# A hybrid RG-LRU and attention block on eight cores: the RG-LRU input projections move into a stage of their own with other PSUM banks

## The chip, the cores and the metric

One Trainium2 chip, eight NeuronCores. Every core runs the same program on one of the eight batch rows (4096 tokens of 1024 channels); nothing passes between cores. The metric is the device time in microseconds of the slowest core.

The engines of a core are TensorE (PE in the profile; its weight loads are PEld), VectorE (DVE), ScalarE (ACT), GpSimd (POOL) and SyncE (SP), which here only issues transfers. Each works through its own list of instructions in order, and they wait for one another by semaphores.

## What is computed

```python
h = rms_norm(x, pre_norm_g[l])
proj = h @ w_in[l]
rnn_x, rnn_gate, q, k, v, attn_gate, merge_logits = jnp.split(proj, SPLIT_POINTS, axis=-1)

c = causal_depthwise_conv(rnn_x, conv_w[l], conv_b[l])          # 4 taps
y_rnn = rg_lru(c, w_rg_a[l], b_rg_a[l], w_rg_x[l], b_rg_x[l], lru_lambda[l])
br_rnn = (y_rnn * jax.nn.silu(rnn_gate)) @ w_rnn_out[l]
...
y_attn = sliding_window_sink_attention(qh, kh, vh, attn_sinks[l])
br_attn = (y_attn * jax.nn.silu(attn_gate)) @ w_attn_out[l]

g_rnn, g_attn = jnp.split(jax.nn.sigmoid(merge_logits + b_gate[l]), N_BRANCH, axis=-1)
out = (g_rnn * br_rnn + g_attn * br_attn) @ w_out[l]
x = x + rms_norm(out, post_norm_g[l])
```

`rg_lru` computes two gates r and i by block-diagonal products with c, a = exp(-8 r softplus(-lambda)), u = sqrt(1 - a²) · (i · c), and the recurrence h[t] = a[t] h[t-1] + u[t].

## The kernel before

A core takes its 4096 tokens in eight chunks of 512 (`TC`). A chunk passes through four stages: R, the RG-LRU branch; A, attention; M, output projections and merge; O, the last projection with norm and residual. `hT` holds the normalised input of the chunk, transposed. Channels lie in eight groups c of 128.

**The stage R** is a software pipeline over c, written by `R_iter(k)`. One call issues, in this order:

- `R1(k+2)`: the piece of weights for group k+2, then on PE (line 414) eight matmuls into bank `pbase` (called X(c) below: rnn_x) and eight into `pbase + 1` (G(c): rnn_gate). ACT copies X out of PSUM (line 422, into `xr`), POOL does three small steps (420, 425, 427), the last of which is the first tap of the convolution.
- for even k the pair k-1, k: `R3a`, on ACT the square roots (481), which need another activation table; `R3b`, on POOL u (488), on DVE the scan (491), on POOL the state copy (495), on DVE the product `ygr` (497).
- `R2(k+1)`: ACT casts the convolution's result (444); PE makes the two gate products, one matmul each (447, 450; R/I(c) below), into `pbase + 2` and `pbase + 3`; ACT does two tanh, the exp and the tanh of G (453, 457, 461, 468); POOL squares a (465); DVE makes w (471) and tmp2 (474). Line 474 is the last reader of bank G(c).
- `R1b(k+2)`: the three other taps of the convolution on DVE (436).

`pbase` is 0 for even c and 4 for odd c, so all eight banks are in use: X in 0 and 4, G in 1 and 5, R/I in 2, 3, 6 and 7. X(c) and G(c) of group k+2 reuse the banks of group k.

**Between chunks** R begins while O ends. O's matmuls (716) fill the banks two by two; DVE reads them out in order of the banks (741, twice four). Then follow in program order `R_iter(-2)`, `R_iter(-1)`, and `O_b2`: DVE adds the residual (757, four times), SP stores each result (759) and reloads the two `xres` buffers (749).

**Weights** come by SP into two slots `wslot` (line 338), one piece per group in R. `load_piece` for piece n also issues piece n+1, which must wait until PE is through with the slot's old piece. So the issues of the pieces stand in SP's list at the places where the stages were written, among O's stores.

**At the start** the f32 weights are cast to bf16 in DRAM by transfers from POOL's queue: first those of groups 0 and 1, then `late_casts_1` (groups 2 to 7, and attention), then `late_casts_2` (all else, and the load of `gpost` on SP), which stands after `R_iter(-1)`.

**The stage A** starts with projections into banks 0 and 1 in turn (line 522); ACT takes the first two out to `qT` (529).

Of the kernel before, what the change touches and what calls it, by code (L numbers as in the profile page):

```python
# [185 lines left out]
def build_program(nch=NCH, last_stages="FRAMO", ndma=24, debug=False):  # L186
# [217 lines left out]
    def R1(c):  # L404
        par, gb, pbase = R_tiles(c)
        ws = load_piece(wR[c], 256)
        xr_ = xr[par]
# [10 lines left out]
        S.op("pe", mm(0, pbase), reads=[("wslot", ws), "hT"], writes=[btok(pbase)])  # L418
        S.op("pe", mm(128, pbase + 1), reads=[("wslot", ws), "hT"], writes=[btok(pbase + 1)])
# [21 lines left out]
    def R2(c):  # L441
        par, gb, pbase = R_tiles(c)
# [450 lines left out]
```

How the kernel before makes its waits and increments, by code:

```python
            def run(e, handle):  # L114
                seen = {}
                cnt = [0]
                class _P:
                    def matmul(self_, *a, **k):
                        cnt[0] += 1
                        return handle.matmul(*a, **k)
                    def transpose(self_, *a, **k):
                        cnt[0] += 1
                        return handle.transpose(*a, **k)
                proxy = _P()
                for o in per_eng[e]:
                    need = {}
                    for d in o.deps:
                        p = ops[d]
                        if not p.signal:
                            continue
                        if (not p.dma) and p.eng == "pe" and e == "pe" and not o.dma:
                            continue
                        if p.semval > need.get(p.semid, 0):
                            need[p.semid] = p.semval
                    for sid, v in need.items():
                        if seen.get(sid, 0) >= v:
                            continue
                        seen[sid] = v
                        handle.wait_ge(sems[sid], v)
                    if e == "pe" and self.count_pe:
                        n0 = cnt[0]
                        ins = o.fn(proxy)
                        self.pe_map.append((o.tag, n0, cnt[0]))
                    else:
                        ins = o.fn(handle)
                    if o.signal:
                        ins.then_inc(sems[o.semid], 16 if o.dma else 1)
```

## Time and profile before

| | |
|---|---|
| time, median of 2 runs | 2379.09 us (2378.19 to 2379.99) |
| the profiled execution's own time | 2377.22 us |
| its span on the slowest core (core 4) | 2375.6 us; the eight cores 2367.5 to 2375.6 |
| busy: PE, DVE, ACT, POOL | 1505.3, 1193.4, 855.0, 469.8 us |
| mean granted TensorE clock | 0.805 of full speed |
| X and G matmuls, line 414 | 1024, 287.4 us busy, 391.2 us idle before them |
| gate products, line 447 | 64 |
| scan, line 491 | 64, 82.0 us busy, 229.0 us idle before them |

How to read the rows further down: a row of the timeline gives start, duration (of all xN instructions together), engine, line, what is written from what, and in brackets how long the engine had been idle and what released it. SPq is SyncE's list; its rows are issues of transfers. All eight chunks show the same pattern to within about a microsecond, apart from the first, which begins while the casts run.

### The profile page before, as it was taken

How to read it: one execution, taken by the hardware profiler on the slowest of the kernel's cores; microseconds unless marked ns; L12 is line 12 of the kernel's file. 1: busy time of each engine (PE TensorE's matmuls, PEld its weight loads, DVE VectorE, ACT ScalarE, POOL GpSimd, SP SyncE). 2: the span in 40 equal slices, each digit the busy share in tenths (PEclk: the TensorE clock that was granted, in tenths of full speed). 3: DMA queues.
4: the chain of work that ended last, by engine and by line, in shares of the span. 5: the costliest groups of instructions: out<-in, count | busy, mean ns of one | idle time of the engine just before them, and what ended most of it. 6: DMA issues, size and time to landing. Idle time of an engine off the chain costs nothing.

```text
span 2375.6 us, 25874 instructions; the slowest of 8 cores (2367.5 to 2375.6 us)
## 1 busy us (share of the span) xinstructions
PE 1505.3 (63%) x7616; PEld 658.2 (28%) x7616; DVE 1193.4 (50%) x1715; ACT 855.0 (36%) x1397; POOL 469.8 (20%) x606
## 2 busy tenths in 40 slices
PE   2004678557694577847685576946776576946776
PEld 1001233223241233312342233412332232412332
DVE  2003584455815575355834567254844558155742
ACT  2004441354324542344313542254413543245411
POOL 1003201250013301241012500142012500133001
PEclk9557778877798787977798777977788787987878
DMA  9994211321123211131122212232213211232112
GB/s 144 114 133 113 74 63 53 107 76 59 54 80 98 82 61 57 63 126 65 63 80 88 73 53 71 65 120 80 65 45 103 88 58 54 80 98 82 43 45 80
DMA packets 153482, 187.45 MB, mean 79 GB/s; under 512 B 4432, under 2 KB 135632, under 8 KB 148432
## 3 DMA queue, kind: packets, MB, share of 16 engines
q1 hardware_dynamic: 152128, 164.82, 21.4%
q0 software_dynamic: 1216, 20.97, 7.1%
q8 instruction: 64, 1.05, 0.2%
q14 instruction: 74, 0.61, 0.1%
HBM read 189.97 MB, written 30.93 MB: 93 GB/s over the span
## 4 chain that ended last, share of the span: by engine, by line
PE 39%; DVE 29%; issue 9%; ACT 6%; another core or an unknown queue 6%; DMA 5%; POOL 4%; DVEq 1%; SPq 1%; ACTq 0%; POOLq 0%
PE ps L658 8%; DVE G L632 8%; DVE G L583 7%; PE ps L522 7%; PE ps L695 5%; PE ps L716 5%; PE ps L414 5%; PE ps L667 4%; DVE G L436 3%; DVE G L491 2%; DMA xres<-x 2%; POOL G L488 2%; DVE G L633 2%; DMA wslot<-scrR 2%
## 5 line engine op out<-in xcount | busy, mean ns | idle before, releaser
L414 PE MATMUL ps<-hT,wslot 128*128 128x512 bf16 x1024 | 287.4, 437 | 391.2 <-DMA wslot<-scrR 260.6
L522 PE MATMUL ps<-hT,wslot 128*128 128x512 bf16 x1280 | 347.4, 434 | 26.0 <-ACT qT L529 26.0
L414 PEld LDWEIGHTS ps<-hT,wslot 128*128 128x128 bf16 x1024 | 107.2, 108 | 561.0 <-issue 480.7
L583 DVE SCALAR_TENSOR_TENSOR G<-dmask_sb,ps 128x256 f32<-128x256 f32 (+1 forms) x624 | 219.9, 369 | 55.8 <-ACT G L587 8.1
L658 PE MATMUL ps<-hT,wslot 128*128 128x512 bf16 x1024 | 246.6, 397 | 0.0
L587 ACT ACTIVATE G<-G 128x512 bf16<-128x512 f32 (+1 forms) x320 | 173.1, 544 | 149.8 <-DVE G L583 147.1
L577 PE MATMUL ps<-qT,kbuf 64*128 64x512 bf16 (+1 forms) x320 | 127.5, 426 | 150.5 <-DVE G L583 150.4
L632 DVE RECIPROCAL G<-G 128x512 f32<-128x512 f32 x64 | 214.6, 3353 | 6.6
L491 DVE TENSOR_TENSOR_SCAN G<-G,hstate 128x512 f32<-128x512 f32 x64 | 82.0, 1282 | 229.0 <-POOL G L488 229.0
L522 PEld LDWEIGHTS ps<-hT,wslot 128*128 128x128 bf16 x1280 | 135.0, 109 | 216.1 <-issue 114.4
L695 PE MATMUL ps<-yga,wao 128*128 128x512 bf16 x512 | 133.1, 407 | 94.2 <-DVE yga L637 94.2
L675 ACT ACTIVATE G<-ps,dc 128x512 f32<-128x512 f32 x64 | 44.0, 687 | 410.2 <-PE ps L658 344.9
L436 DVE SCALAR_TENSOR_TENSOR G<-xr,pv,G 128x512 f32<-128x512 f32 x192 | 158.3, 825 | 22.4 <-POOL xr L420 8.2
L682 DVE SCALAR_TENSOR_TENSOR G<-G,ps 128x512 f32<-128x512 f32 x64 | 44.0, 687 | 249.9 <-PE ps L667 249.9
L704 POOL TENSOR_TENSOR mrg<-G 128x512 bf16<-128x512 f32 x64 | 81.1, 1267 | 433.5 <-DVE G L701 433.5
L658 PEld LDWEIGHTS ps<-hT,wslot 128*128 128x128 bf16 x1024 | 103.7, 102 | 133.6 <-issue 24.6
L422 ACT ACTIVATE xr<-ps 128x512 f32<-128x512 f32 x64 | 38.4, 600 | 272.7 <-PE ps L414 272.6
L667 PE MATMUL ps<-ygr,wro 128*128 128x512 bf16 x512 | 121.0, 379 | 0.0
L716 PE MATMUL ps<-wo,mrg 128*128 128x512 bf16 x512 | 115.1, 387 | 6.8 <-ACT hT L393 4.2
L558 DVE SCALAR_TENSOR_TENSOR G<-G,ps 128x512 f32<-128x512 f32 x64 | 43.9, 686 | 146.8 <-ACT G L555 105.1
L471 DVE SCALAR_TENSOR_TENSOR G<-G 128x512 f32<-128x512 f32 x64 | 44.1, 689 | 131.0 <-ACT G L457 131.0
L465 POOL TENSOR_TENSOR G<-G 128x512 f32<-128x512 f32 x64 | 80.3, 1254 | 101.8 <-ACT G L461 75.6
(88 smaller groups left out, 1923.5 us busy)
## 6 DMA issues: line engine op xcount, KB each, us to landing
wslot<-scrA SPq DMA_DIRECT2D x32, 1408.0 KB, 6.0
wslot<-scrR SPq DMA_DIRECT2D x64, 512.0 KB, 4.0
wslot<-scrM SPq DMA_DIRECT2D x64, 512.0 KB, 4.0
xt<-x SPq DMA_DIRECT2D x32, 512.0 KB, 8.4
xres<-x SPq DMA_DIRECT2D x32, 512.0 KB, 5.6
out<-G SPq DMA_DIRECT2D x32, 512.0 KB, 3.4
scrA<-wA POOLq DMA_DIRECT2D x1, 5632.0 KB, 83.2
scrM<-wM POOLq DMA_DIRECT2D x1, 4096.0 KB, 113.3
```

What stands on the lines that cost most here:

```text
L414: ins = e.matmul(bank(b), lhsT=wslot[ws][:, d, col0:col0 + 128], rhs=hT[:, d, :], start=(d == 0), stop=(d == 7))
L436: S.op("dve", (lambda c=c, xr_=xr_, cv=cv, k=k: lambda e: e.scalar_tensor_tensor(out=g32(cv), in0=xr_[:, k:k + TC], scalar=pv[:, PV_CW + c ...
L491: S.op("dve", (lambda c=c, a_=a_, u_=u_, y_=y_: lambda e: e.tensor_tensor_scan(out=g32(y_), data0=g32(a_), data1=g32(u_), initial=hstate[: ...
L522: ins = e.matmul(bank(b), lhsT=wslot[ws][:, d, col0:col0 + 128], rhs=hT[:, d, :], start=(d == 0), stop=(d == 7))
L577: S.op("pe", (lambda kb=kb, pr=pr, q0=q0, w_=w_, sbk=sbk, kb_=kb_: lambda e: e.matmul(bank(sbk)[:, 0:2 * w_], lhsT=kb_[pr, kb * 128:(kb + ...
L583: S.op("dve", (lambda j=j, head=head, w_=w_, sbk=sbk, sci=sci, msk=msk: lambda e: e.scalar_tensor_tensor(out=g32(sci)[:, j * w_:(j + 1) * ...
L587: S.op("act", (lambda kb=kb, ph=ph, w_=w_, sci=sci: lambda e: e.activation(out=gbf(PT0 + kb)[:, ph * 512:ph * 512 + 2 * w_], in_=g32(sci)[ ...
L632: S.op("dve", lambda e: e.reciprocal(out=g32(A_DS), in_=g32(A_DS)), reads=[("G", A_DS)], writes=[("G", A_DS)])
L658: ins = e.matmul(bank(b), lhsT=wslot[ws][:, d, col0:col0 + 128], rhs=hT[:, d, :], start=(d == 0), stop=(d == 7))
L667: ins = e.matmul(bank(b), lhsT=wt[:, c, m * 128:(m + 1) * 128], rhs=src[:, c, :], start=(c == 0), stop=(c == 7))
L695: ins = e.matmul(bank(b), lhsT=wt[:, c, m * 128:(m + 1) * 128], rhs=src[:, c, :], start=(c == 0), stop=(c == 7))
L716: ins = e.matmul(bank(pbase + hf), lhsT=mrg[:, m, tt * 128:(tt + 1) * 128], rhs=wo[:, m, hf * 512:(hf + 1) * 512], start=(m == 0), stop=(m ...
```

## The change

`R1` loses its matmuls to a new stage `R0(c)`, which loads the piece and writes X(c) and G(c). `R_iter(k)` calls `R0(k+3)` first, so the projections run three groups ahead of the scans and not two. The convolution `R1b(k+2)` moves from the end of `R_iter(k)` to directly behind `R1(k+2)`, ahead of the pair's scans and of `R2`. The banks are new: G(c) in bank c mod 3, X(c) in 3 or 4, R/I in 5 and 6 for every group; bank 7 is not used in R. A call `R_iter(-3)` is added in front, at the start and between chunks. `late_casts_2` moves up to `late_casts_1`.

```diff
-    def R1(c):
-        par, gb, pbase = R_tiles(c)
+    def RB_G(c):
+        return c % 3
+
+    def RB_X(c):
+        return 3 + (c % 2)
+    RB_R, RB_I = 5, 6
+
+    def R0(c):
         ws = load_piece(wR[c], 256)
...
-        S.op("pe", mm(0, pbase), reads=[("wslot", ws), "hT"], writes=[btok(pbase)])
-        S.op("pe", mm(128, pbase + 1), reads=[("wslot", ws), "hT"], writes=[btok(pbase + 1)])
+        S.op("pe", mm(0, RB_X(c)), reads=[("wslot", ws), "hT"], writes=[btok(RB_X(c))])
+        S.op("pe", mm(128, RB_G(c)), reads=[("wslot", ws), "hT"], writes=[btok(RB_G(c))])
+
+    def R1(c):
+        par, gb, _pb = R_tiles(c)
+        pbase = RB_X(c)
...
     def R2(c):
-        par, gb, pbase = R_tiles(c)
+        par, gb, _pb = R_tiles(c)
+        pb1, pb2, pb3 = RB_G(c), RB_R, RB_I
...
     def R_iter(k):
+        if 0 <= k + 3 < 8:
+            ph("R0(%d)" % (k + 3), R0, k + 3)
         if 0 <= k + 2 < 8:
             ph("R1(%d)" % (k + 2), R1, k + 2)
+            ph("R1b(%d)" % (k + 2), R1b, k + 2)
         if k % 2 == 0:
...
         if 0 <= k + 1 < 8:
             ph("R2(%d)" % (k + 1), R2, k + 1)
-        if 0 <= k + 2 < 8:
-            ph("R1b(%d)" % (k + 2), R1b, k + 2)
 
     ph("Fpre", F_pre, 0)
     late_casts_1()
+    late_casts_2()
     ph("Ftr", F_tr, 0)
+    R_iter(-3)
     R_iter(-2)
     R_iter(-1)
-    late_casts_2()
     for ch in range(nch):
...
         if ch + 1 < nch:
+            R_iter(-3)
             R_iter(-2)
             R_iter(-1)
```

In the rows of order that follow, `ps2_i` is the pair of banks 2i and 2i+1, and line numbers of the changed kernel are twelve higher from R2 on (414 is 418 there, 447 is 459, 450 is 462, 716 is 728).

TensorE between chunks, from the last matmuls of O on, before:

```order
L716 MATMUL ps2_3<-wo,mrg 128x512 x16
L414 MATMUL ps2_0<-hT,wslot0 128x512 x16
L414 MATMUL ps2_2<-hT,wslot1 128x512 x16
L447 MATMUL ps2_1<-G,wga 128x512
L450 MATMUL ps2_1<-G,wgx 128x512
L414 MATMUL ps2_0<-hT,wslot0 128x512 x16
L447 MATMUL ps2_3<-G,wga 128x512
L450 MATMUL ps2_3<-G,wgx 128x512
```

and with the change:

```order
L728 MATMUL ps2_3<-wo,mrg 128x512 x16
L418 MATMUL ps2_1<-hT,wslot0 128x512 x8
L418 MATMUL ps2_0<-hT,wslot0 128x512 x8
L418 MATMUL ps2_2<-hT,wslot1 128x512 x8
L418 MATMUL ps2_0<-hT,wslot1 128x512 x8
L418 MATMUL ps2_1<-hT,wslot0 128x512 x16
L459 MATMUL ps2_2<-G,wga 128x512
L462 MATMUL ps2_3<-G,wgx 128x512
L418 MATMUL ps2_2<-hT,wslot1 128x512 x8
L418 MATMUL ps2_0<-hT,wslot1 128x512 x8
L459 MATMUL ps2_2<-G,wga 128x512
L462 MATMUL ps2_3<-G,wgx 128x512
```

The gate products of group 0 stood behind four groups of eight matmuls (X and G of groups 0 and 1) and now stand behind six; X(0) goes to bank 3 and no longer to bank 0; from there on each pair of gate products stands behind one more group's projections than before.

SyncE between chunks, from the first piece of the next chunk on, before:

```order
L338 DMA wslot<-scrR 128x8x256
L749 DMA xres<-x 128x1024 x2
L338 DMA wslot<-scrR 128x8x256 x2
L759 DMA out<-G 128x1024
L749 DMA xres<-x 128x1024
L759 DMA out<-G 128x1024
L749 DMA xres<-x 128x1024
L759 DMA out<-G 128x1024 x2
L338 DMA wslot<-scrR 128x8x256 x5
```

and with the change:

```order
L338 DMA wslot<-scrR 128x8x256
L761 DMA xres<-x 128x1024 x2
L338 DMA wslot<-scrR 128x8x256 x3
L771 DMA out<-G 128x1024
L761 DMA xres<-x 128x1024
L771 DMA out<-G 128x1024
L761 DMA xres<-x 128x1024
L771 DMA out<-G 128x1024 x2
L338 DMA wslot<-scrR 128x8x256 x4
```

One more piece (group 3's) is issued ahead of the four stores `out<-G`, and the next one (group 4's) is now the first behind them.

VectorE at the end of R (groups 5 to 7), before:

```order
L471 SCALAR_TENSOR_TENSOR G<-G 128x512
L474 SCALAR_TENSOR_TENSOR G<-G,ps_2 128x512
L436 SCALAR_TENSOR_TENSOR G<-xr,pv,G 128x512 x3
L471 SCALAR_TENSOR_TENSOR G<-G 128x512
L474 SCALAR_TENSOR_TENSOR G<-G,ps_0 128x512
L436 SCALAR_TENSOR_TENSOR G<-xr,pv,G 128x512 x3
L491 SCALAR_TENSOR_TENSOR G<-G,hstate 128x512
L497 SCALAR_TENSOR_TENSOR ygr<-G 128x512
L491 SCALAR_TENSOR_TENSOR G<-G,hstate 128x512
L497 SCALAR_TENSOR_TENSOR ygr<-G 128x512
L471 SCALAR_TENSOR_TENSOR G<-G 128x512
L474 SCALAR_TENSOR_TENSOR G<-G,ps_2 128x512
```

and with the change (436 is 447, 471 is 483, 474 is 486, 491 is 503, 497 is 509):

```order
L509 SCALAR_TENSOR_TENSOR ygr<-G 128x512
L483 SCALAR_TENSOR_TENSOR G<-G 128x512
L486 SCALAR_TENSOR_TENSOR G<-G,ps_1 128x512
L447 SCALAR_TENSOR_TENSOR G<-xr,pv,G 128x512 x3
L483 SCALAR_TENSOR_TENSOR G<-G 128x512
L486 SCALAR_TENSOR_TENSOR G<-G,ps_0 128x512
L503 SCALAR_TENSOR_TENSOR G<-G,hstate 128x512
L509 SCALAR_TENSOR_TENSOR ygr<-G 128x512
L503 SCALAR_TENSOR_TENSOR G<-G,hstate 128x512
L509 SCALAR_TENSOR_TENSOR ygr<-G 128x512
L483 SCALAR_TENSOR_TENSOR G<-G 128x512
L486 SCALAR_TENSOR_TENSOR G<-G,ps_0 128x512
```

The last convolution (three taps) stood behind tmp2 of group 6 and ahead of the scans of 5 and 6; it now stands ahead of w and tmp2 of group 6.

## Rows read from the trace of the kernel before

**Rows 1.** TensorE's waits, whole span: waiter, releaser, total us, times, longest

```profile
PE ps L414 <- DMA wslot<-scrR: 260.6, 8, 144.5
...
PE ps L414 <- DVE G L474: 113.2, 39, 5.0
PE ps L447 <- ACT G L444: 94.6, 40, 7.2
```

**Rows 2.** Timeline, first chunk's start: start us, us, engine line op [idle, releaser]

```profile
51.39 0.69 DVE L474 SCALAR_TENSOR_TENSOR G<-G,ps 128x512 f32<-128x512 f32 x1 [0.42 <-ACT G L468]
...
192.19 5.53 PE L414 MATMUL ps<-hT,wslot 128*128 128x512 bf16 x16 [144.52 <-DMA wslot<-scrR]
...
203.43 0.69 DVE L474 SCALAR_TENSOR_TENSOR G<-G,ps 128x512 f32<-128x512 f32 x1 [0.49 <-ACT G L468]
...
204.26 1.89 PE L414 MATMUL ps<-hT,wslot 128*128 128x512 bf16 x8 [2.82 <-DVE G L474]
```

**Rows 3.** Timeline, O stage of chunk 0 into RG-LRU stage of chunk 1

```profile
441.76 5.36 DVE L741 SCALAR_TENSOR_TENSOR G<-ps,sso,gpost 128x512 f32<-128x512 f32 x8
...
442.88 7.07 PE L414 MATMUL ps<-hT,wslot 128*128 128x512 bf16 x32 [2.31 <-DVE G L741]
...
446.62 0.52 SPq L338 DMA_DIRECT2D wslot<-scrR  x1
...
450.36 0.38 PE L447 MATMUL ps<-G,wga 128*128 128x512 bf16 x1 [0.41 <-ACT G L444]
...
453.39 0.69 DVE L474 SCALAR_TENSOR_TENSOR G<-G,ps 128x512 f32<-128x512 f32 x1 [0.50 <-ACT G L468]
...
456.55 3.42 DVE L757 TENSOR_TENSOR G<-G,xres 128x1024 f32<-128x1024 f32 x2
...
468.97 1.41 SPq L338 DMA_DIRECT2D wslot<-scrR  x2
...
474.69 5.93 PE L414 MATMUL ps<-hT,wslot 128*128 128x512 bf16 x16 [16.60 <-DMA wslot<-scrR]
...
480.45 0.38 PE L447 MATMUL ps<-G,wga 128*128 128x512 bf16 x1
```

**Rows 4.** Timeline, RG-LRU stage of chunk 1, two steps and the next

```profile
494.09 0.68 DVE L474 SCALAR_TENSOR_TENSOR G<-G,ps 128x512 f32<-128x512 f32 x1
...
494.92 3.57 PE L414 MATMUL ps<-hT,wslot 128*128 128x512 bf16 x8 [5.01 <-DVE G L474]
...
501.64 0.69 DVE L474 SCALAR_TENSOR_TENSOR G<-G,ps 128x512 f32<-128x512 f32 x1 [0.56 <-ACT G L468]
...
503.03 1.31 POOL L427 TENSOR_SCALAR G<-xr,pv 128x512 f32<-128x512 f32 x1
...
506.11 1.28 DVE L491 TENSOR_TENSOR_SCAN G<-G,hstate 128x512 f32<-128x512 f32 x1 [1.23 <-POOL G L488]
...
512.18 0.68 DVE L474 SCALAR_TENSOR_TENSOR G<-G,ps 128x512 f32<-128x512 f32 x1
```

**Rows 5.** Timeline, end of that stage and start of the attention stage

```profile
514.60 1.30 POOL L427 TENSOR_SCALAR G<-xr,pv 128x512 f32<-128x512 f32 x1
...
519.66 0.69 DVE L474 SCALAR_TENSOR_TENSOR G<-G,ps 128x512 f32<-128x512 f32 x1 [0.50 <-ACT G L468]
...
520.27 3.28 DVE L436 SCALAR_TENSOR_TENSOR G<-xr,pv,G 128x512 f32<-128x512 f32 x3
...
523.47 1.27 DVE L491 TENSOR_TENSOR_SCAN G<-G,hstate 128x512 f32<-128x512 f32 x1
...
529.53 0.68 DVE L474 SCALAR_TENSOR_TENSOR G<-G,ps 128x512 f32<-128x512 f32 x1
...
533.14 2.74 PE L522 MATMUL ps<-hT,wslot 128*128 128x512 bf16 x8 [3.32 <-ACT qT L529]
```

**Rows 6.** Line 427, all 64: duration in ns least/median/most, first and last start

```profile
L427 POOL TENSOR_SCALAR G<-xr,pv x64: 767/1302/1317, 42.5 to 2155.9; 128x512 f32<-128x512 f32 x64
```

**Rows 7.** Line 338's transfers (weight pieces), issue to landing, us

```profile
DMA to landing us min/median/max: 3.8/4.1/130.2
```

More of the change, by code:

```diff
@@ L402, in R_tiles @@
         return par, gb, par * 4
-    def R1(c):
-        par, gb, pbase = R_tiles(c)
+    def RB_G(c):
[4 more added lines that the diff above has]
+    def R0(c):
         ws = load_piece(wR[c], 256)
-        xr_ = xr[par]
-        cv = gb + 0
         def mm(col0, b, ws=ws):
@@ L417, in mm @@
             return f
-        S.op("pe", mm(0, pbase), reads=[("wslot", ws), "hT"], writes=[btok(pbase)])
-        S.op("pe", mm(128, pbase + 1), reads=[("wslot", ws), "hT"], writes=[btok(pbase + 1)])
+        S.op("pe", mm(0, RB_X(c)), reads=[("wslot", ws), "hT"], writes=[btok(RB_X(c))])
[3 more added lines that the diff above has]
+        pbase = RB_X(c)
+        xr_ = xr[par]
+        cv = gb + 0
         S.op(EW, (lambda c=c, xr_=xr_: lambda e: e.tensor_copy(out=xr_[:, 0:3], in_=cstate[:, c, 0:3]))(),
@@ L467, in R2 @@
              reads=[("G", a_)], writes=[("G", e2_)])
-        S.op("act", (lambda tg_=tg_, pbase=pbase: lambda e: e.activation(
-            out=g32(tg_), in_=bank(pbase + 1), func=AF.Tanh, scale=0.5))(),
-             reads=[btok(pbase + 1)], writes=[("G", tg_)])
+        S.op("act", (lambda tg_=tg_, pb1=pb1, pb2=pb2, pb3=pb3: lambda e: e.activation(
+            out=g32(tg_), in_=bank(pb1), func=AF.Tanh, scale=0.5))(),
+             reads=[btok(pb1)], writes=[("G", tg_)])
         S.op("dve", (lambda ti_=ti_, cv=cv, w_=w_: lambda e: e.scalar_tensor_tensor(
@@ L473, in R2 @@
              reads=[("G", ti_), ("G", cv)], writes=[("G", w_)])
-        S.op("dve", (lambda tg_=tg_, tmp2_=tmp2_, pbase=pbase: lambda e: e.scalar_tensor_tensor(
-            out=g32(tmp2_), in0=g32(tg_), scalar=1.0, in1=bank(pbase + 1), op0=ALU.add, op1=ALU.mult))(),
-             reads=[("G", tg_), btok(pbase + 1)], writes=[("G", tmp2_)])
+        S.op("dve", (lambda tg_=tg_, tmp2_=tmp2_, pb1=pb1, pb2=pb2, pb3=pb3: lambda e: e.scalar_tensor_tensor(
+            out=g32(tmp2_), in0=g32(tg_), scalar=1.0, in1=bank(pb1), op0=ALU.add, op1=ALU.mult))(),
+             reads=[("G", tg_), btok(pb1)], writes=[("G", tmp2_)])
     def R3a(c):
```

24 lines of the change are left out of this document (12 added, 12 removed).

## The prediction

> **What bounds the kernel now.** I first read which waits TensorE has, then three stretches of the timeline: the first chunk's start, the passage from one chunk to the next, and a whole R stage with its end. No engine is full; each stretch has its own chain. TensorE's waits for lines 414 and 447 are the ones the change touches: 260.6 us for weight pieces (144.5 of it once, at the start), 113.2 us for line 474, 94.6 us for the cast of line 444 [rows 1].
>
> At the start TensorE stands until 192.19 because the piece of group 2 is behind the weight casts [rows 2]. Between chunks it stands 16.6 us for group 3's piece, whose issue comes behind the four stores at 468.97 [rows 3]. Within R the steps alternate. A heavy step (even k, with the scans of two groups) runs from tmp2 at 501.64 to tmp2 at 512.18, 10.54 us, and its chain is ScalarE's roots, GpSimd's u and the scans; a light step, 494.09 to 501.64, takes 7.55 us: tmp2, then G's eight matmuls, the gate products, three activations, tmp2 [rows 4]. In it the G matmuls take 3.57 us, after 5.01 us of idle TensorE.
>
> **Steady steps: nothing to gain.** The change lets the projections run three groups ahead, but gives G three banks. G(k+3) overwrites bank (k+3) mod 3, which is group k's, and waits for tmp2 of group k. Before, G(k+2) overwrote group k's bank as well. Both stand in the same step, right ahead of the gate products of group k+1. So the wait for line 474 stays, the idle time ahead of it stays, and so do the 3.57 us: a light step remains 7.55 us. X is indeed ready a step earlier, but ScalarE's copy out of X followed closely on its previous work anyway.
>
> The trace shows a 5 us gap of TensorE that repeats in each pair of steps [rows 4]. The Trainium skill, page Perfetto Trace Analysis, section Matmul Optimizations, says "Ensure all 8 PSUM banks are being leveraged". Before, R used all eight; the change uses seven, so by this rule there is no gain either. The same page takes a repeating bubble as a possible sign of too few buffers; by that the change should help, which is the first rival below.
>
> In the heavy step the convolution now stands ahead of the scans and needs GpSimd's first tap of the same step. That tap ended at 504.34 and the scan began at 506.11 [rows 4]. Lower bound of the cost 0: with VectorE idle beside it the tap takes 0.77 us in place of 1.31 [rows 6], so it would end near 503.5 and three further taps fit in before u is there. Upper bound: start at 504.34 with the slow 3.28 us of [rows 5], 1.5 us late. I take 0.3, nearer the floor, since VectorE will be idle then. Two such steps per chunk (k = 2 and 4) in eight chunks: 16 x 0.3 = +4.8 us.
>
> **End of R: a gain.** In the last light step no projection is left for TensorE, as G(7) was done a step earlier. The gate products of group 6 no longer stand behind G(7) (which would start 0.8 after tmp2 at 512.18 and take 3.57 as in the light step). VectorE then bounds: the convolution of group 7 starts when its first tap is there (it ended at 515.90, and about 514.3 if it runs at the fast duration), takes some 2.7, then w, then tmp2 at about 517.6 where it was 519.66: 2.0 us. That convolution stood ahead of the scan, 520.27 to 523.47 [rows 5]; it is gone from there: 3.2 us more. So tmp2 of group 7 moves from 529.53 to about 524.3, and ScalarE gets to the first `qT` 5.2 us sooner. But the attention stage's second projection now goes to bank 1, and bank 1 is G(7): it waits for that tmp2, starts at 525.15, and at half clock (3.57) ends at 528.7, where TensorE before went on at 533.14 [rows 5]: 4.4. I take 4.8, the middle; bounds 3.5 (tap at 515.9) and 5.7. Eight chunks: -38.4 us.
>
> **Between chunks: a loss.** X(0) goes to bank 3 and no longer to bank 0. VectorE reads the banks out at 5.36 / 8 = 0.67 us each, so bank 3 is free 3 x 0.67 = 2.0 us later: X(0) at 444.9 instead of 442.88. Eight matmuls take 7.07 / 4 = 1.77, so the issue of group 2's piece, which waits for G(0) (446.62 before), comes at 448.6, and lands 4.1 us later [rows 7], at 452.7. TensorE reaches it at 452.0, waits 0.7, and needs another 3.7 for X(2) and G(2), since these now stand ahead of the gate products of group 0: those start at 456.4 in place of 450.36. tmp2 of group 0 followed 3.03 later (453.39), so now at 459.4, and the first residual add (line 757), right behind it, at 460.2; it was at 456.55, because the convolution of group 1 stood between [rows 3]. That is +3.7. From here all goes on as before: adds, store, reload, adds, stores, then a piece (12.4 us from the first add to the issue), its landing (5.7), two groups of matmuls, the gate products of group 2 (480.45). That the piece is now group 4's and not group 3's helps nothing: R0(4) stands ahead of the gate products of group 2 in TensorE's list, just as group 3's projections did. So the prefetched piece buys no time, and the whole chain is 3.7 us late.
>
> Then the clock. TensorE was idle 2.31 us ahead of X(0) and will be 4.3. After 2.82 us of idle time eight matmuls took 1.89 [rows 2], which is full clock; after 5.01 they took 3.57 [rows 4], half clock. 4.3 lies between: 0 to 1.7 us, I take 0.9. The Trainium skill, page TensorE: Matmul & The Clock Gate, Part 1, has half rate as the state of an idle array and full rate as earned by activity; the two rows agree, and by the page alone either outcome is possible here. Together +4.6 for each of seven passages, +32.2 us; bounds 3.0 (piece not waited for) and 6.2 (half clock, and slow landing).
>
> **The start.** The piece of group 2 lands when the casts are through, and their amount and order don't change, so 192.19 stays. But the gate products of group 0, which were done long before (tmp2 at 51.39), now stand behind R0(2) in TensorE's list and fall behind the stall: one more light step after it, 7.55, less 1.7 as TensorE will be at full clock (1.89 for G as at 204.26) and less about 1 since its cast is ready. I take +5; bounds 3.7 and 7.6 [rows 2]. The earlier cast issues (POOL, some 2 us) and `gpost` lie beside the wait for the input: 0; without that cover 2 us.
>
> **Sum** against the profiled execution's 2377.22: +32.2 + 5 + 4.8 - 38.4 = +3.6, or 2380.8. The median of the runs, 2379.09, is 1.9 above that execution, so the forecast is 2383 us. All low ends together (21 + 3.7 + 0 - 45.6) give -21, 2358; all high ends (43.4 + 7.6 + 24 - 28) give +47, 2426.
>
> **Rivals.**
> - The wait for line 474 goes away. Then G and the gate products leave the light step's chain, and VectorE's convolution, w and tmp2 remain, about 4 us: 3.5 saved in three light steps of eight chunks, 84 us, 2295. For it speaks the 5.01 us gap, against it that the bank's releaser is the same instruction. 5%.
> - The passage costs nothing, because group 3's projections are done early and the later steps catch up: -32, 2351. Against it: TensorE takes its list in order, so the gate products of group 2 cannot pass R0(4). 10%.
> - Slower: the convolution ahead of the scans costs its full 1.5 us in 16 heavy steps, +24 in place of +4.8: 2402. It decides from the point where GpSimd's tap ends later than about 503.5, that is 2.6 before the scan's 506.11. 13%.
> - The clock is down for both X(0) and G(0) in all seven passages: 3.4 in place of 0.9, +17.5: 2400. Speaks for it: 4.3 is nearer to 5.01 than to 2.82. 12%.
>
> **Chances.** The forecast has 60%. The range 2350 to 2412 takes in the second, third and fourth rival, and leaves out the first and the far ends. Faster or slower by over 2% (48 us; about what a measurement of this kernel can tell from no change) needs the first rival or several others at once: 6% faster, 4% slower, 90% within.
>
> **What would show it.** Right: the waits of TensorE for line 474's successor stay near 113 us with gaps of about 5; pairs of steps stay near 18.1 us; the gate products of group 2 come about 40 + 4 us after the last matmul of O; from the last heavy step's tmp2 to the third projection of A 4 to 5 us less. Wrong: gaps of 474 under 2 us, light steps near 4 to 6 us, a passage no longer than before, or the first stall ending at another time than 192.

## The result, and the profile after

The changed kernel takes 2392.6 us (median of eleven runs, from 2387.6), the kernel before, run beside it on the same chip, 2377.3 us (ten runs, from 2374.5): ratio 1.0058, 95% interval 1.0047 to 1.0069. Runs in which the cores of one die or of both were granted a lower TensorE clock are left out of all ratios here; where they move a median the text gives the lowest time instead, and from the profile of the kernel with both orders and group 7's convolution late, which is of such a run, it takes only the steps within R. The change is within 2%, on the slower side, and about 10 us above the forecast of 2383. The profiled execution took 2389.4 us, its span on the slowest core (core 4) 2387.9; the mean granted clock of the cores is 0.797 to 0.802, where it was 0.804 to 0.807. TensorE is busy 1512.2 us, VectorE 1198.1, ScalarE 852.7, GpSimd 429.1.

Below, a passage is the way from the read-out of one chunk's O banks to tmp2 of group 2 in the next chunk, and a step is the time from tmp2 of one group to that of the next. TensorE's waits after, in the form of [rows 1] (waiter, releaser, total us, times, longest):

```profile
PE ps L418 <- DMA wslot<-scrR: 247.6, 16, 144.5
...
PE ps L459 <- ACT G L456: 121.8, 38, 8.4
...
PE ps L418 <- DVE G L486: 91.5, 33, 6.6
```

The wait on the last reader of G's bank is still there (91.5 us where [rows 1] has 113.2), with a longest of 6.6; six of its 39 occurrences are gone, and the wait of the gate products for the cast has grown from 94.6 to 121.8.

The timeline of the passage from chunk 0 to chunk 1 and of the stage behind it, answering [rows 3] to [rows 5] (start us, duration, engine, line, idle time and what ended it):

```profile
444.00 5.36 DVE L753 SCALAR_TENSOR_TENSOR G<-ps,sso,gpost 128x512 f32<-128x512 f32 x8
...
447.07 8.75 PE L418 MATMUL ps<-hT,wslot 128*128 128x512 bf16 x32 [4.26 <-DVE G L753]
...
456.61 3.61 PE L418 MATMUL ps<-hT,wslot 128*128 128x512 bf16 x16 [0.78 <-DMA wslot<-scrR]
...
460.06 0.38 PE L459 MATMUL ps<-G,wga 128*128 128x512 bf16 x1
...
463.10 0.69 DVE L486 SCALAR_TENSOR_TENSOR G<-G,ps 128x512 f32<-128x512 f32 x1 [0.50 <-ACT G L480]
...
463.70 2.35 DVE L769 TENSOR_TENSOR G<-G,xres 128x1024 f32<-128x1024 f32 x2
...
489.97 0.69 DVE L486 SCALAR_TENSOR_TENSOR G<-G,ps 128x512 f32<-128x512 f32 x1 [0.56 <-ACT G L480]
...
501.19 0.68 DVE L486 SCALAR_TENSOR_TENSOR G<-G,ps 128x512 f32<-128x512 f32 x1
...
502.02 3.57 PE L418 MATMUL ps<-hT,wslot 128*128 128x512 bf16 x8 [6.30 <-DVE G L486]
...
508.59 0.69 DVE L486 SCALAR_TENSOR_TENSOR G<-G,ps 128x512 f32<-128x512 f32 x1 [0.49 <-ACT G L480]
...
509.68 0.77 POOL L438 TENSOR_SCALAR G<-xr,pv 128x512 f32<-128x512 f32 x1
...
510.63 3.28 DVE L447 SCALAR_TENSOR_TENSOR G<-xr,pv,G 128x512 f32<-128x512 f32 x3 [1.35 <-POOL G L438]
511.06 1.45 POOL L500 TENSOR_TENSOR G<-G 128x512 f32<-128x512 f32 x1 [0.61 <-ACT G L493]
...
513.83 1.28 DVE L503 TENSOR_TENSOR_SCAN G<-G,hstate 128x512 f32<-128x512 f32 x1
...
519.88 0.68 DVE L486 SCALAR_TENSOR_TENSOR G<-G,ps 128x512 f32<-128x512 f32 x1
...
520.94 1.28 ACT L493 ACT_TABLE_LOAD   x1 [0.16 <-POOL G L477]
...
522.18 3.96 DVE L447 SCALAR_TENSOR_TENSOR G<-xr,pv,G 128x512 f32<-128x512 f32 x3 [1.62 <-POOL G L438]
...
526.66 0.68 DVE L486 SCALAR_TENSOR_TENSOR G<-G,ps 128x512 f32<-128x512 f32 x1
...
533.31 0.68 DVE L486 SCALAR_TENSOR_TENSOR G<-G,ps 128x512 f32<-128x512 f32 x1
534.13 6.42 PE L534 MATMUL ps<-hT,wslot 128*128 128x512 bf16 x16 [2.69 <-DVE G L486]
```

What is to be seen. From the read-out of O's banks (the row of eight) to tmp2 of group 0 it is now 463.10 - 444.00 = 19.1 us, where [rows 3] give 453.39 - 441.76 = 11.6. Then the tmp2 rows: 489.97 (group 2), 501.19, 508.59, 519.88, 526.66, 533.31 (group 7). The heavy steps are 11.22 and 11.29 (10.60 and 10.54 before); the light one between them is 7.40 (over all chunks 7.49, before 7.52), with a gap of TensorE ahead of G that is not smaller but larger: 6.30 where [rows 4] have 5.01. The two last steps, from group 5 to 6 and from 6 to 7, are 6.78 and 6.65, where they were 7.48 and 9.87 [rows 5].

Summed over the eight chunks, from marks that stand in both traces (the first row of the first chunk's tmp2(2); the read-out, tmp2(2) and tmp2(7) of every chunk):

| stretch | predicted, us | measured, us |
|---|---|---|
| start, to tmp2 of group 2 | +5 | +4.6 |
| seven passages, read-out to tmp2 of group 2 | +32.2 | +26.4 |
| sixteen heavy steps | +4.8 | +11.9 |
| eight ends: the last two steps, and attention, M and O up to the read-out | -38.4 | -30.9 + 1.4 = -29.5 |
| light steps | 0 | -0.2 |
| behind the last read-out | 0 | -0.9 |
| all | +3.6 | +12.3 |

The last line is the difference of the two spans, 2387.9 - 2375.6.

### The profile page after: what moved, and what is told of

Its sections match the earlier page's. It is cut to its first block, busy times and chain, and to the rows that moved or that the text cites. A ratio compares the mean times of both kernels' runs of the same rounds, so it can differ in the third digit from the quotient of the medians.

```text
span 2387.9 us, 25860 instructions; the slowest of 8 cores (2376.2 to 2387.9 us)
## 1 busy us (share of the span) xinstructions
PE 1512.2 (63%) x7616; PEld 657.8 (28%) x7616; DVE 1198.1 (50%) x1715; ACT 852.7 (36%) x1397; POOL 429.1 (18%) x606
## 4 chain that ended last, share of the span: by engine, by line
PE 41%; DVE 28%; issue 9%; another core or an unknown queue 6%; DMA 6%; ACT 5%; POOL 4%; DVEq 1%; SPq 1%; ACTq 0%; POOLq 0%
PE ps L534 9%; PE ps L670 8%; DVE G L644 8%; DVE G L595 7%; PE ps L418 6%; PE ps L707 5%; PE ps L728 5%; PE ps L679 4%; DVE G L447 3%; DMA wslot<-scrR 3%; DVE G L503 3%; DMA xres<-x 2%; DVE G L645 2%; DVE G L640 2%
## 5 line engine op out<-in xcount | busy, mean ns | idle before, releaser
L418 PE MATMUL ps<-hT,wslot 128*128 128x512 bf16 x1024 | 282.9, 434 | 369.2 <-DMA wslot<-scrR 247.6
L534 PE MATMUL ps<-hT,wslot 128*128 128x512 bf16 x1280 | 366.8, 452 | 25.9 <-DVE G L486 25.7
L670 PE MATMUL ps<-hT,wslot 128*128 128x512 bf16 x1024 | 245.9, 396 | 0.0
L447 DVE SCALAR_TENSOR_TENSOR G<-xr,pv,G 128x512 f32<-128x512 f32 x192 | 169.7, 884 | 116.6 <-POOL G L438 79.9
```

Of the source, the lines that this page charges most:

```text
L418: ins = e.matmul(bank(b), lhsT=wslot[ws][:, d, col0:col0 + 128], rhs=hT[:, d, :], start=(d == 0), stop=(d == 7))
L447: S.op("dve", (lambda c=c, xr_=xr_, cv=cv, k=k: lambda e: e.scalar_tensor_tensor(out=g32(cv), in0=xr_[:, k:k + TC], scalar=pv[:, PV_CW + c ...
L534: ins = e.matmul(bank(b), lhsT=wslot[ws][:, d, col0:col0 + 128], rhs=hT[:, d, :], start=(d == 0), stop=(d == 7))
L670: ins = e.matmul(bank(b), lhsT=wslot[ws][:, d, col0:col0 + 128], rhs=hT[:, d, :], start=(d == 0), stop=(d == 7))
```

## The experiments

Line numbers are those of the changed kernel, except where a kernel starts from the one before.

**Where X(0) goes.** The two bank functions change places in the order of the banks, so that X(0) takes the bank that O frees first.

```diff
     def RB_G(c):
-        return c % 3
+        return 2 + (c % 3)
     def RB_X(c):
-        return 3 + (c % 2)
+        return c % 2
```

> The changed kernel with X in banks 0 and 1 and G in banks 2 to 4, nothing else altered. Theory (bank 3 is read out late, and the longer idle time drops TensorE to half clock): X(0) starts 2.0 us earlier against the first output read-out, its 32 matmuls take 7.07 us and not 8.75, so each of seven passages is 3.7 us shorter, 26 us in all, and the second projection of A no longer waits for tmp2 of group 7 (25.7 us of waits gone, some 6 us of it in the time). Time 2360 to 2367. Rival (the gate products stand behind one more group whatever the banks are, and the piece sets the passage): gate products of group 0 at the same place, 2385 to 2393.

It takes 0.9990 of the time before (0.9973 to 1.0006), 16 us less than the change.

```profile
446.24 5.36 DVE L753 SCALAR_TENSOR_TENSOR G<-ps,sso,gpost 128x512 f32<-128x512 f32 x8
447.36 7.07 PE L418 MATMUL ps<-hT,wslot 128*128 128x512 bf16 x32 [2.31 <-DVE G L753]
```

That is its timeline at the same passage: X(0) starts 1.1 us after the read-out, as before the change, and the 32 matmuls take 7.07 again, not 8.75 (in six of the seven passages). Both parts of the passage's first cost are there and go with the bank. From read-out to tmp2 of group 7 it is 86.5 us on average, 2.7 less than with the change, 19 us in seven passages. The time fell by less than the 25 to 32 us that I had expected, and by more than the rival allowed; neither range was met. What is missing is behind R: the attention stage no longer waits for tmp2 of group 7, but its third projection waits for the copies of `qT` (28.1 us in eight waits), as before the change, and from tmp2 of group 7 to the read-out the eight chunks take 1494.4 us where the changed kernel took 1485.7. The two profiled executions differ by 8.6 us, the ratios by 16 (10 to 23 by their intervals).

**X(0) one bank earlier only** separates the clock from the bank.

```diff
-        return c % 3
+        return (0, 1, 3)[c % 3]
...
-        return 3 + (c % 2)
+        return 2 + 2 * (c % 2)
```

> The changed kernel with X(0) in bank 2 and not 3 (odd X in 4, G in 0, 1, 3): TensorE is idle 3.5 us ahead of X(0), where it was 2.2 with bank 0 (32 matmuls in 7.07 us) and 4.1 with bank 3 (8.75 us). Theory (the clock falls somewhere between, and above 3.3): 7.07 us, the passage 2.4 us shorter, ratio 0.999 to 1.001. Rival (half clock at 3.5 already): 8.75 us, 0.7 us shorter, ratio 1.003 to 1.005.

```profile
444.59 5.36 DVE L753 SCALAR_TENSOR_TENSOR G<-ps,sso,gpost 128x512 f32<-128x512 f32 x8
446.91 7.07 PE L418 MATMUL ps<-hT,wslot 128*128 128x512 bf16 x32 [3.51 <-DVE G L753]
```

The ratio is 1.0003 (0.9984 to 1.0022). In all seven passages TensorE was idle 3.3 to 3.6 us and then took 7.07; with the change it is idle 3.9 to 4.3 and takes 8.75 in all seven. So bank 3 costs 2 us through its place in the read-out and 1.7 more through the clock: the granted clock over the 32 matmuls is 0.80 after the change and 1.00 here and before. The other cores bear this out, with exceptions: of the 56 passages of all eight cores 49 took 7.07 us in the kernel before and 51 here, and none with the change.

**The projections behind the gate products.** This is the same depth of three with another place in TensorE's list.

```diff
     def R_iter(k):
-        if 0 <= k + 3 < 8:
-            ph("R0(%d)" % (k + 3), R0, k + 3)
...
             ph("R2(%d)" % (k + 1), R2, k + 1)
+        if 0 <= k + 3 < 8:
+            ph("R0(%d)" % (k + 3), R0, k + 3)
```

> The changed kernel with R0(k+3) issued as the last thing of the step and not the first, so that the gate products stand ahead of the projections in TensorE's list. Theory (the list order is what eats the gain): light steps fall from 7.5 to about 5.6 us (tap, three further taps, w, tmp2), the gate products of group 0 start about 4 us earlier, those of group 2 no longer wait for group 4's piece, so a passage is 7 to 8 us shorter, and the first chunk's step is no longer behind the stall. Sum about -70 us: 2315 to 2335. Rival (banks and clock cause the loss, the order in TensorE's list does not matter): 2385 to 2393, light steps 7.5.

The ratio is 0.9733 (0.9714 to 0.9752), from 2316.2 us on. Its timeline in the steady part and at its passage:

```profile
442.99 8.75 PE L418 MATMUL ps<-hT,wslot 128*128 128x512 bf16 x32 [4.27 <-DVE G L753]
...
451.58 0.38 PE L459 MATMUL ps<-G,wga 128*128 128x512 bf16 x1
...
490.00 0.68 DVE L486 SCALAR_TENSOR_TENSOR G<-G,ps 128x512 f32<-128x512 f32 x1
...
496.03 0.68 DVE L486 SCALAR_TENSOR_TENSOR G<-G,ps 128x512 f32<-128x512 f32 x1
496.29 0.77 POOL L438 TENSOR_SCALAR G<-xr,pv 128x512 f32<-128x512 f32 x1 [1.59 <-ACT G L456]
496.38 0.38 PE L459 MATMUL ps<-G,wga 128*128 128x512 bf16 x1 [2.88 <-ACT G L456]
...
496.81 3.62 PE L418 MATMUL ps<-hT,wslot 128*128 128x512 bf16 x16
...
500.48 1.28 DVE L503 TENSOR_TENSOR_SCAN G<-G,hstate 128x512 f32<-128x512 f32 x1
...
506.54 0.68 DVE L486 SCALAR_TENSOR_TENSOR G<-G,ps 128x512 f32<-128x512 f32 x1
```

The light step is 496.03 - 490.00 = 6.03, the heavy one 506.54 - 496.03 = 10.51. All sixteen projection matmuls now run in one piece at full clock behind the gate products, and the gate products wait only for their cast (226.9 us in 56 waits; the wait on line 486 is down to 2.9 us). That the heavy step fell from 11.25 to 10.5 as well I had not expected. GpSimd's first tap now starts 0.3 us after tmp2, not 1.1 (509.68 after 508.59), and the scan starts 4.45 after tmp2 and not 5.24: in the light step VectorE's convolution is now what comes last, so the copy of X and even the roots of this pair are over before tmp2. In the passage the gate products of group 0 come 8.6 us after X(0) and not 13.0. Most of the gain is there: from the read-out to tmp2 of group 2 a passage takes 38.8 us on average where the change has 45.7, which is 49 of the 72 us between the two spans; light and heavy steps give 12 each.

**The same in the loop only**, with groups 0 to 2 first:

```diff
-        if 0 <= k + 3 < 8:
+        if 0 <= k + 3 < 3:
             ph("R0(%d)" % (k + 3), R0, k + 3)
...
+        if 3 <= k + 3 < 8:
+            ph("R0(%d)" % (k + 3), R0, k + 3)
```

> The changed kernel with R0(3) to R0(7) last in their steps, but R0(0) to R0(2) first as in the change. Theory (both places matter): light steps stay at 6.0 us and the gate products of group 2 don't wait for a piece, but those of group 0 stand 13.0 us behind X(0) again and not 8.6, 4 us for each of seven passages and one step behind the stall at the start: ratio 0.985 to 0.990. Rival (only the steps inside the loop matter): 0.973 to 0.976.

It gives 0.9857 (0.9841 to 0.9873). Light steps are 6.03, and the passage up to the first add is about that of the change (in most of them 13.0 from X(0) to the gate products, and 18.1 to 20.5 from the read-out to the first add). Behind it the step from group 1 to 2, which belongs to the loop, takes 6.0 and not 9.5. So of the 3.25% between the change and the preceding experiment, 2.0 come from the order inside the loop, half of it in that one step of each passage, and 1.2 from the order of groups 0 to 2.

**Order alone, without the depth.** The kernel before, with `R1` moved behind `R2`:

```diff
     def R_iter(k):
-        if 0 <= k + 2 < 8:
-            ph("R1(%d)" % (k + 2), R1, k + 2)
...
         if 0 <= k + 2 < 8:
+            ph("R1(%d)" % (k + 2), R1, k + 2)
             ph("R1b(%d)" % (k + 2), R1b, k + 2)
```

> The kernel before, depth of two and its banks kept, with R1 moved behind R2 in the step. It asks whether R0 last needs the third group of depth. Theory (it does): X(k+2) is now computed after the gate products, so ScalarE's copy, the tap and the convolution of the same group follow in one chain, about 8.7 us per light step; ratio 0.99 to 1.02. Rival (only the order in TensorE's list matters): light steps about 6 us, ratio about 0.975.

```profile
766.19 5.24 PE L414 MATMUL ps<-hT,wslot 128*128 128x512 bf16 x16
...
769.86 0.60 ACT L422 ACTIVATE xr<-ps 128x512 f32<-128x512 f32 x1 [1.34 <-PE ps L414]
...
771.71 3.56 DVE L436 SCALAR_TENSOR_TENSOR G<-xr,pv,G 128x512 f32<-128x512 f32 x3 [2.32 <-POOL G L427]
...
775.36 0.63 ACT L444 ACTIVATE G<-G 128x512 bf16<-128x512 f32 x1 [2.45 <-DVE G L436]
776.14 0.46 PE L447 MATMUL ps<-G,wga 128*128 128x512 bf16 x1 [4.71 <-ACT G L444]
```

The ratio is 1.0303 (1.0272 to 1.0333), above the 0.99 to 1.02 that I had expected; light steps are 9.05, as expected up to 0.4, and heavy ones 11.7 to 12.7, for which I had put down no loss. With two groups of depth the projection of this step is wanted at once: matmuls, copy, tap, convolution, cast and gate products follow one another in its timeline, each waiting for the last. Behind the gate products the projections are free only where a whole group is already waiting in PSUM. That is what the third group is good for. The comparison is not of the depth alone: `R1` took ScalarE's copy and GpSimd's tap with it behind `R2`, since they can't stand ahead of the matmuls that they read, and the convolution stands there too.

**The convolution of groups 2 to 6 back behind `R2`**, in the changed kernel:

```diff
-            ph("R1b(%d)" % (k + 2), R1b, k + 2)
+            if not 0 <= k < 5:
+                ph("R1b(%d)" % (k + 2), R1b, k + 2)
...
+        if 0 <= k < 5:
+            ph("R1b(%d)" % (k + 2), R1b, k + 2)
```

> The changed kernel with the convolution of groups 2 to 6 back behind R2, as before the change; groups 0, 1 and 7 stay in front. Theory (in the two full heavy steps of a chunk the convolution waits for GpSimd's tap and delays the scan by 0.7 us): heavy steps return from 11.25 to 10.55 us, 16 x 0.7 = 11 us less, 2379 to 2384. Rival (the 0.7 comes from other work in the step): unchanged, 2390 to 2394.

A miss: 1.0104 (1.0087 to 1.0122), slower than the change. The heavy steps do fall to 10.52, so the 0.7 us of the change is the convolution ahead of the scans. In the passage the step from group 1 to 2 grows to 12 to 13 us (9.5 with the change), but the one from 0 to 1 shrinks as much (14.3, was 17.1). What is lost is at the end of R, where the last two steps are 7.42 and 9.34 (6.83 and 6.65 with the change), 3.3 us in each of eight chunks:

```profile
525.70 0.68 DVE L486 SCALAR_TENSOR_TENSOR G<-G,ps 128x512 f32<-128x512 f32 x1
526.30 2.65 DVE L447 SCALAR_TENSOR_TENSOR G<-xr,pv,G 128x512 f32<-128x512 f32 x3
...
532.97 1.28 ACT L493 ACT_TABLE_LOAD   x1
```

The convolution of group 6 starts only behind tmp2 of group 5 (525.70), the cast and the gate products of group 6 behind that, and ScalarE gets to the table load of the roots of groups 5 and 6 7.3 us after tmp2 of group 5.

**The convolution early in the kernel before:**

```diff
             ph("R1(%d)" % (k + 2), R1, k + 2)
+            ph("R1b(%d)" % (k + 2), R1b, k + 2)
...
-        if 0 <= k + 2 < 8:
-            ph("R1b(%d)" % (k + 2), R1b, k + 2)
```

> The kernel before with one part of the change alone: the convolution directly behind R1. Theory: heavy steps 10.5 to 11.2 us (+11 us in all), the scans at the end of R 3.2 us earlier (-26 us), the first residual add between chunks 2.3 us earlier, as the convolution of group 1 no longer stands ahead of it (-16 us): 2343 to 2355. Rival (TensorE's chain covers all of it): within 5 us of 2377.

Also a miss: 0.9972 (0.9961 to 0.9984), when I had expected 0.9 to 1.4% less. Heavy steps are 11.2 (+0.7, as in the change). The first add is mostly 2.5 us earlier against the read-out (12.3, was 14.8); from it to tmp2 of group 2 it takes 28 to 29 us in the first four passages and 25 to 26 in the last three (27 before), so that tmp2 of group 2 is 2.0 earlier on average. The last step is 9.35 where it was 9.86. The early convolution alone takes 0.5 us from the end of R, not the 3.2 that the prediction put down to it.

**Only group 7's convolution late**, in the changed kernel, to find what does make the end shorter:

```diff
-            ph("R1b(%d)" % (k + 2), R1b, k + 2)
+            if k != 5:
+                ph("R1b(%d)" % (k + 2), R1b, k + 2)
...
+        if k == 5:
+            ph("R1b(%d)" % (k + 2), R1b, k + 2)
```

> The changed kernel with only the convolution of group 7 moved back behind R2(6), so ahead of the last scans. From tmp2 of group 5 to that of group 7 the kernel before took 17.35 us, the changed one 13.5, and the kernel before with only the convolution moved 16.8. Theory 1 (as in the prediction: the gain of 3.2 us is the convolution that no longer stands ahead of the scans): these two steps take 16.7 us again, the time is 20 to 26 us above the changed kernel's. Theory 2 (the gain is the head start of group 6's activations, whose gate products no longer stand behind G(7); the convolution only fills the wait): 12 to 13.5 us, the time 0 to 12 us below the changed kernel's.

```profile
520.21 0.68 DVE L486 SCALAR_TENSOR_TENSOR G<-G,ps 128x512 f32<-128x512 f32 x1
...
521.66 0.67 DVE L486 SCALAR_TENSOR_TENSOR G<-G,ps 128x512 f32<-128x512 f32 x1
...
522.96 3.96 DVE L447 SCALAR_TENSOR_TENSOR G<-xr,pv,G 128x512 f32<-128x512 f32 x3 [0.63 <-POOL G L438]
...
526.84 1.28 DVE L503 TENSOR_TENSOR_SCAN G<-G,hstate 128x512 f32<-128x512 f32 x1
```

Its timeline from tmp2 of group 5 on: tmp2 of group 6 follows after 1.45 us, because all that it needs was there; the convolution stands ahead of the scan again; and the two steps together, 1.45 + 11.25 = 12.7, are not longer than the change's 13.4 but shorter. The ratio is 1.0004 (0.9990 to 1.0018). So the gain at the end isn't that the convolution is gone from ahead of the scan. It is that all of group 6's work up to its activations is done before tmp2 of group 5, so that ScalarE can begin the roots of groups 5 and 6 right behind it: their table load stands 1.06 us after tmp2 of group 5 with the change (520.94 after 519.88). In the kernel before it came 7.4 us after it (512.18 in [rows 4]), as one more row of its timeline shows:

```profile
519.57 1.28 ACT L481 ACT_TABLE_LOAD   x1
```

Two things held group 6 back there, and the change took both away: its gate products stood behind G(7), and its convolution stood behind tmp2 of group 5. The two experiments before this one took away one each. With the convolution early and G(7) still in front, the table load comes 7.0 to 7.4 us after tmp2 of group 5 and the two last steps take 16.8 us; with G(7) gone and the convolution late (groups 2 to 6), 7.3 and 16.8. The kernel before has 7.3 to 7.4 and 17.3, the change 1.06 and 13.5. So either half alone gives 0.6 us, and both together 3.9.

Of the 9.5 us between the spans of this kernel and the changed one, 5.9 are these two steps; the stages from tmp2 of group 7 to the read-out are 6.5 us shorter in eight chunks as well, and other stretches a little longer.

**Both orders together** (the banks of the first experiment, the order of the third):

```diff
-        return c % 3
+        return 2 + (c % 3)
...
-        return 3 + (c % 2)
+        return c % 2
...
-        if 0 <= k + 3 < 8:
-            ph("R0(%d)" % (k + 3), R0, k + 3)
...
             ph("R2(%d)" % (k + 1), R2, k + 1)
+        if 0 <= k + 3 < 8:
+            ph("R0(%d)" % (k + 3), R0, k + 3)
```

> R0 last in the step and X in banks 0 and 1: the two edits that each made it faster, together. Theory (independent costs: two waits of different origin between chunks): the 16 us of the banks come on top of R0 last, ratio to the kernel before 0.963 to 0.969. Rival (with R0 last the passage is bound by the residual's transfers alone): as with R0 last alone, 0.973.

0.9696 (0.9665 to 0.9726), just above the first theory's range of 0.963 to 0.969. Where the 32 matmuls run at full clock, the gate products come 7.6 us behind X(0), and read-out to tmp2 of group 7 is about 76 us against 79.3 in the third experiment. The profiled execution took 2316.4 us, the shortest 2295.4. Two things are seen in it that take time: in the last three passages the 32 matmuls took 8.7 us after an idle time of only 2.1 to 2.2, and the cores' spans differ by up to 24 us with the same program. On cores 4 and 5 the last chunk takes 206 us from tmp2 of group 7 to the read-out, on the six others 185 to 187.

```profile
core 4: us, PE busy (x) PEld busy (x) DVE busy (x) ACT busy (x) POOL busy (x), PEclk, DMA share, GB/s
...
2200.00:2250.00 50.00, 43.62 (x157) 18.01 (x162) 11.46 (x13) 6.87 (x10) 6.32 (x5) 0.74 0.15 45
```

This is core 4's row of the table by windows; its TensorE was granted 0.74 in that stretch, core 0's 0.93. No run here says why one core and not another, and how much of the gap to the theory's range comes from this is open.

**With group 7's convolution late as well** (the edit of the experiment before last, on top of "both orders"):

> R0 last, X in banks 0 and 1, and group 7's convolution behind R2(6): the three edits that helped, together. Theory (independent places): the 0.8 us per chunk at the end of R and its follow-up, 0.5% in the earlier comparison, come on top of the other two: ratio to the kernel before 0.962 to 0.967. Rival (the later stages take it back): 0.969 or more.

0.9584 (0.9571 to 0.9598), from 2281.2 us on, better than expected. The steps within R are 6.03, 10.5, and 1.45 + 11.3 at the end. That end is 0.7 us shorter than with both orders alone, 6 us in eight chunks, while the ratios differ by 1.1% (27 us, and 16 at the least by their intervals). Where the rest comes from is not shown.

**u for both groups before the scans.** In the heavy step GpSimd makes u of the first group, copies the state after the first scan, and then makes u of the second. Here, on top of the last kernel, `R3b` is split: u for both groups, then scan, copy and product. The scan's dependence on the carried state, which was one for all groups, is kept for each group apart; so the experiment changes the order and the dependence together.

```diff
             for cc in pair:
                 ph("R3b(%d)" % cc, R3b, cc)
+            for cc in pair:
+                ph("R3c(%d)" % cc, R3c, cc)
```

> The last kernel, with GpSimd's two u of a pair issued ahead of the two state copies, and the state's dependence kept per group. It asks what bounds a heavy step. Theory (GpSimd's list: the second u stands behind the state copy, which waits for the first scan; the scans are 3.44 us apart for 1.28 us of scan and 0.69 of product): the scans follow 2 us apart, heavy steps fall from 10.5 to 9.0 to 9.5 us, three per chunk, ratio 0.950 to 0.960. Rival (ScalarE's table loads and roots bound the step): heavy steps 10.3 to 10.5, ratio as without it.

```profile
488.12 2.94 POOL L500 TENSOR_TENSOR G<-G 128x512 f32<-128x512 f32 x2
488.34 4.13 DVE L447 SCALAR_TENSOR_TENSOR G<-xr,pv,G 128x512 f32<-128x512 f32 x3 [0.54 <-POOL G L438]
...
492.38 1.28 DVE L507 TENSOR_TENSOR_SCAN G<-G,hstate 128x512 f32<-128x512 f32 x1
...
494.38 1.28 DVE L507 TENSOR_TENSOR_SCAN G<-G,hstate 128x512 f32<-128x512 f32 x1
```

The second scan follows the first by 2.0 us and not by 3.45 (513.83 and 517.28 after the change), and the second heavy step of a chunk is 9.86 (tmp2 at 487.12 and at 496.98; expected 9.0 to 9.5, but the convolution beside the two u takes 4.13). The first one is 9.86 to 11.6, on average 10.4, and the two last steps take 13.0 where they took 12.7. Ratio 0.9549 (0.9535 to 0.9562), 2273.4 us: the fastest of all, 5.1% under the change.

**The late casts back behind `R_iter(-1)`**, in the changed kernel:

```diff
     late_casts_1()
-    late_casts_2()
     ph("Ftr", F_tr, 0)
     R_iter(-3)
     R_iter(-2)
     R_iter(-1)
+    late_casts_2()
```

> The changed kernel with late_casts_2 back behind R_iter(-1). Prediction and theory: the piece of group 2 still lands when the last cast has, near 192 us, ratio 1.004 to 1.008 as the changed kernel. Rival (the earlier issue of casts and gpost shifts the first stall by some us): outside of that.

```profile
62.48 1.40 SPq L338 DMA_DIRECT2D wslot<-scrR  x2
...
118.01 5.43 PE L418 MATMUL ps<-hT,wslot 128*128 128x512 bf16 x16 [70.28 <-DMA wslot<-scrR]
...
127.14 1.04 POOL L477 TENSOR_TENSOR G<-G 128x512 f32<-128x512 f32 x1 [79.33 <-ACT G L473]
...
128.13 0.64 POOL L287 DMA_DIRECT2D wro<-wO  x1
...
211.70 6.36 PE L418 MATMUL ps<-hT,wslot 128*128 128x512 bf16 x16 [69.21 <-DMA wslot<-scrR]
```

The ratio is 1.0013 (0.9988 to 1.0037), against 1.0047 to 1.0069 for the change: the intervals don't meet, so moving the casts up did cost something. The way is another than I had expected. The one stall of 144.5 us falls into two. The piece of group 2, issued at 62.48, is there at 118.0, when only the first casts were in the queue; GpSimd then has line 477 of group 0 ahead of its last casts and issues those from 128.13 on; the piece of group 5 waits behind them until 211.7. In between R does three groups' work, and tmp2 of group 7 comes at 253.6 and not at 259.0. Those two are of different cores (6 and 4), but all eight cores agree: tmp2 of group 7 of the first chunk comes at 246.7 to 253.9 us here and at 255.7 to 261.1 with the change, and the medians of the eight spans are 2377.0 and 2382.5. So the earlier issue cost about 5 to 7 us in these two executions; the intervals of the ratios allow 2 to 19.

## Why the prediction was right, and where its steps were off

The time and its range held, and so did the main point: the change is no gain, because it does not touch what the step waits for. But the sum was near partly by luck: the heavy steps and the ends of R cost 7 and 9 us more than their terms said, and the passages 6 less.

**Steady steps: right.** G(k+3) goes to the bank of G(k), so the releaser is the same instruction; light steps stayed at 7.49 (sum of eight: -0.2 us), and the gap ahead of G grew from 5.01 to 6.30: X's eight matmuls take 1.89 us in both, but they now start 0.7 sooner after the tmp2 ahead of them, and the next tmp2 comes 0.6 later. The Trainium skill, page Perfetto Trace Analysis, section Optimization Strategy, reads a repeating bubble as a possible sign of too few buffers; here a third bank for G left the bubble in place, and putting the projections behind the gate products took the wait on the bank away with the banks unchanged (91.5 us, then 2.9); what TensorE waits for in the step is then the cast. The prediction didn't see that: it named the wait on the bank as the step's limit, when G's matmuls cost 3.57 us in the step mostly because they stood ahead of the gate products. Moving them behind is worth 1.5 us in a light step.

**The passage: right in its parts, 5.8 us too dear in the sum.** Bank 3 is free 2 us later; X(2) and G(2) come ahead of the gate products; the piece that is now early buys no time. Those are the rows at 447.07 and 456.61. The clock was put at 0.9 between bounds of 0 and 1.7; it was at the upper bound, in all seven passages. The first add is 4.9 us later against the read-out (19.7, was 14.8), where 4.6 was said. What was left out is a gain behind it: the pair of adds takes 2.35 us and no longer 3.42 [rows 3], so tmp2 of group 2 is 3.8 us later and not 4.6.

**Heavy steps: the term was mis-sized**, 0.3 said, 0.74 measured, 16 times (+11.9 in place of +4.8). The tap did end early, as the prediction said (0.77 us, done at 510.45, which is 1.9 after tmp2). What failed is the step after it: the three further taps were taken to fit in before u is there, in the 2.6 us from 503.5 to 506.11. They stand beside u on GpSimd (511.06, 1.45 us) and take 3.28. So the scan starts 5.24 after tmp2 where it was 4.47.

**End of R: the size was near, the reason wrong.** Said -5.2 for tmp2 of group 7; measured -30.9 / 8 = -3.9. First part, 2.0 said for the step from group 5 to 6, 0.6 measured (0.7 in the chunk shown): the tap was there at 522.07, 2.2 after tmp2 of group 5, as said, but the convolution took 3.96 and not 2.7, and w and tmp2 of group 6 stood behind it. Second part, 3.2 said and 3.2 measured, but "it is gone from there" was not the cause, as the runs with an early convolution in the kernel before (0.5 us) and with group 7's convolution late in the changed one (not longer, but 0.7 shorter) show. It is the convolution of group 6, not of group 7, that had to be early, together with G(7) out of the way. The cause is that the roots start 6.3 us sooner after tmp2 of group 5 (1.06, was 7.4), and the chain from them to tmp2 of group 7 is 2.4 longer (12.4, was 10.0): -3.9.

**Attention: near.** Its second projection does wait for tmp2 of group 7 (2.69 us in the row at 534.13) and starts at half clock; 0.4 us was taken for that. The stretch from tmp2 to the read-out is between 1.7 shorter and 2.4 longer than before, +1.4 us in all chunks together.

**The start: right in its sum** (+4.6 for +5; the stall ends at 191.49). That the casts' new place is free was said as "0", since they lie beside the wait for the input. Against the kernel before that holds; against the changed kernel with the casts left in their old place it does not, as the last experiment shows: the last casts' early issue keeps the one long stall, where the old place would have allowed two short ones with work between. In the kernel before the same stall was there [rows 2], because nothing of the stage stood ahead of the casts that needed the late piece.

**The slower rivals.** "Clock down in all passages" came true in X(0)'s half, "the convolution costs its full 1.5" by half. The two that spoke for a gain did not: the wait on tmp2 stayed, and no passage was free.

## What to carry to other kernels

A deeper pipeline buys nothing by itself when the new work is put at the front of the engine's list: the engine takes it in order, and what the next step waits for stands behind it. Put the work that is wanted latest last, and then the depth pays (3.0% slower than the kernel before with two groups, 2.7% faster with three, the projections last in both). Where two things hold the same instruction back, taking away either one can be worth almost nothing (0.6 us at the end of R) and both together several times that (3.9). When a rotation of banks is chosen at a stage's border, let the first write take the bank that the stage before frees first, and when an elementwise operation is moved, price it by the rows in which the neighbour engine works beside it.

## What the hardware showed that I had not expected

- **The clock behind a short idle time.** The same 32 matmuls took 7.07 us after 2.1 to 3.6 us of idle TensorE (kernel before, X(0) in bank 2) and 8.75 after 3.9 to 4.3 (the change), in seven passages each. The Trainium skill, page TensorE: Matmul & The Clock Gate, Part 1, has the idle array at half rate, and the rows agree. But it isn't a sure line. In five passages of the slowest cores (one with the first experiment's banks, three in "both orders", one with the early convolution) 8.7 us followed an idle time of only 2.1 to 2.2, and on all eight cores together this holds for 7 of 56 passages of the kernel before. The other way round, one passage of the kernel with the order in the loop only took 7.07 after 3.94.
- **VectorE beside GpSimd.** The three taps of line 447 take 2.47 us while GpSimd is still, 3.28 beside one u, 3.96 beside u and a square, 4.1 to 4.4 beside two u. GpSimd's tap takes 0.77 alone and 1.30 beside VectorE's work [rows 6].
- **A transfer of SyncE's queue behind casts of another queue.** The 512 KB piece issued near 63 us was there at 118 or at 191.5, according to how much GpSimd's queue had been given before; at other times it takes 4.1.
- **Cores of one chip with one program**: in 50 us of the last chunk of "both orders" TensorE was granted 0.93 on core 0 and 0.74 on core 4, and the spans of the eight cores differ by up to 24 us.
